# Sixteen experts in blocks of 64 seats, two at a time on column tiles in single precision, with the overflow in twelve items of 32 seats

### Which function is being tuned?

```python
g_idx = jnp.argmax(t @ w_rg + b_rg, axis=-1)                 # one of 4 groups per token
e_sel = (t @ w_re + b_re) of that group                      # 4 experts per group
top_v, top_i = lax.top_k(e_sel, 2)                           # two experts per token
gate = softmax(top_v) * softmax(group logits)[g_idx]
for e in range(16):
    he = jax.nn.silu(t @ w_gate[e]) * (t @ w_up[e])          # 1024 -> 512
    y = y + gate[:, e:e + 1] * (he @ w_down[e])              # 512 -> 1024
```

### What does the change do?

Seats are now given by expert: 64 for each of the 16 experts (eight blocks of two experts), and assignments above 64 go to up to twelve items of 32 seats (three blocks of four items), which are given to the crowded experts as the data need them. A block's two experts (or four items) are computed by matmuls on separate column tiles of 64 (or 32) columns, each with its own weights, directly in float32 from the loaded slots: the high and low parts of the weights, and of the hidden values, are no longer made. The weights of items come in half units of 0.5 MB into eight places of their own; the load of an item that isn't assigned is skipped at run time, while the item's matmuls run in any case. The overflow half steps stand among the main ones. Routing ranks tokens by expert instead of by group; the gather comes in three chunks, of which two lie inside the experts' stage; each block's result is scattered as soon as it is there (11 blocks instead of 5).

```diff
-BLOCKS = N_GROUPS + 1
-ROOM = 128 * BLOCKS
-PAIRS = BLOCKS * PER_GROUP
-MOE_HIGHS = 4
-GATHERS = 20
+SEATS = 64
+MAIN_PAIRS = EXPERTS // 2
+ITEM_SEATS = 32
+OVER_ITEMS = 12
+QUADS = OVER_ITEMS // 4
+BLOCKS = MAIN_PAIRS + QUADS
+MAIN_ROOM, OVER_ROOM = EXPERTS * SEATS, OVER_ITEMS * ITEM_SEATS
+ROOM = MAIN_ROOM + OVER_ROOM
+GATHER_CHUNKS = ((0, 512), (512, 1024), (MAIN_ROOM, ROOM))
+GATHERS = len(GATHER_CHUNKS) * KT
+OVER_SETS = 2
...
+        for p in range(MAIN_PAIRS):
+            whole(p, "gate")
             if p:
-                self.units += [(p - 1, "down", half) for half in range(2)]
-        self.units += [(PAIRS - 1, "down", half) for half in range(2)]
-        self.at = {u: n for n, u in enumerate(self.units)}
-
-    def highs_beside(self, p):
-
-        after = self.first_of[p + 1] + MOE_HIGHS if p + 1 < PAIRS else len(self.units)
-        return list(range(self.first_of[p] + MOE_HIGHS, after))
-
-
-GATHER_ON_ACT = [n < 8 or n in (16, 17) for n in range(GATHERS)]
-GATHER_BANKS = 7
+                half_step(*waiting.pop(0))
+            else:
+                self.steps.append(("gather", 1, 0))
+            whole(p, "up")
+            if p % 2:
+                half_step(*waiting.pop(0))
+            if p:
+                whole(p - 1, "down")
+            else:
+                self.steps += [("gather", 2, 0), ("spread", 0, 0)]
+            self.steps.append(("turn", p, 0))
+            if p:
+                half_step(*waiting.pop(0))
+        assert not waiting
+        whole(MAIN_PAIRS - 1, "down")
+        self.steps += behind
...
+    def over(n):
+        _, part, item, row = moe.sets[n]
+        if n >= OVER_SETS:
+            sp.wait_ge(s.over_used.sem, s.over_used.at(0, n - OVER_SETS + 1))
+        for i in range(4):
+            if item + i not in experts:
+                experts[item + i] = sp.value_load(m.assigned[0:1, item + i:item + i + 1], min_val=0, max_val=EXPERTS - 1)
+            place = 4 * (n % OVER_SETS) + i
+            src = units[bass.ds(experts[item + i] * 6 + row, 1), :, 1024 * part:1024 * part + 1024].rearrange("u p n -> p (u n)")
+            sp.dma_start(m.over_slots[place], src, cond=assigned > item + i, bounds_check="skip_entire_dma").then_inc(m.landed_over[n % OVER_SETS].sem, 16)
...
+    for overflow, n in moe.loads:
+        if overflow:
+            if assigned is None:
+                sp.wait_ge(s.overflow_known.sem, 1)
+                assigned = sp.value_load(m.assigned[0:1, OVER_ITEMS:OVER_ITEMS + 1], min_val=0, max_val=OVER_ITEMS)
+            over(n)
         else:
-            if overflowing is None:
-                sp.wait_ge(s.overflow_known.sem, 1)
...
+    pe.wait_ge(s.selected.sem, 1)
+    before, whole, hot = m.counting[:, 0, :], m.counting[:, 1, :], m.selected
+    nc.tensor.matmul(m.ranks[:, 0, :], before, hot[:, 0, :], start=True, stop=True)
+    nc.tensor.matmul(m.ranks[:, 1, :], whole, hot[:, 0, :], start=True, stop=False)
+    nc.tensor.matmul(m.ranks[:, 1, :], before, hot[:, 1, :], start=False, stop=True)
+    nc.tensor.matmul(m.crowd, whole, hot[:, 0, :], start=True, stop=False)
+    tick(nc.tensor.matmul(m.crowd, whole, hot[:, 1, :], start=False, stop=True), s.ranked)
     pe.wait_ge(s.placed.sem, 1)
     pe.wait_ge(s.h2_high.sem, 2)
-    for n in range(GATHERS):
-        if n == 8:
-            pe.wait_ge(s.h2_low.sem, 2)
-        bank = m.gather_bank(n)
-        if n >= GATHER_BANKS:
-            done, count = m.gather_read(n - GATHER_BANKS)
-            pe.wait_ge(done.sem, count)
-        elif n >= GEMM_BANKS:
-            pe.wait_ge(s.h2_low.sem, 1 if n < GEMM_BANKS + 2 else 2)
-        tiles = [(n // KT, n % KT, 0, slice(0, 512))] if n < 16 else [((n - 16) // 2, 4 * (n % 2) + i, 128 * i, slice(512, ROOM)) for i in range(4)]
-        for part, k, at, places in tiles:
-            rows = (m.h2t_high, m.h2t_low)[part]
-            for b in range(2):
-                ins = nc.tensor.matmul(bank[:, at:at + places.stop - places.start], rows[:, b, 128 * k:128 * k + 128], m.place[:, b, places],
-                                       start=(b == 0), stop=(b == 1))
-        tick(ins, s.gathered)
+    for n in range(3):
+        gather_part(nc, m, n, 0)
+    pe.wait_ge(s.h2_low.sem, 2)
+    for n in range(3):
+        gather_part(nc, m, n, 1).then_inc(s.gathered.sem, 1)
+    for n in range(3, KT):
+        if n == KT - 1:
+            gather_wait(pe, m, 3)
+        gather_part(nc, m, n, 0)
+        gather_part(nc, m, n, 1).then_inc(s.gathered.sem, 1)
...
+def gather_part(nc, m, n, part):
+    first_seat, end = GATHER_CHUNKS[n // KT]
+    k = n % KT
+    rows = (m.h2t_high, m.h2t_low)[part]
+    for b in range(2):
+        ins = nc.tensor.matmul(m.gather_bank(n)[:, 0:end - first_seat], rows[:, b, 128 * k:128 * k + 128], m.place[:, b, first_seat:end],
+                               start=(part + b == 0), stop=(part + b == 2))
+    return ins
...
-        for i, (a, b) in enumerate(((0, 0), (0, 1), (1, 0))):
-            ins = nc.tensor.matmul(out, x[a], w[b], start=first and i == 0, stop=last and i == 2, **kw)
-        return ins
-
-    def weights(n):
-        return m.moe_high[n % MOE_HIGHS], m.slots_low[n % SLOTS]
-
-    def wide(p, kind, out):
-
-        block = p // PER_GROUP
-        for half in range(2):
-            n = moe.at[p, kind, half]
-            low_ready(n)
-            high, low = weights(n)
-            for k in range(4):
-                at = 512 * k
-                ins = product(out, [m.slotted(block, part)[:, 4 * half + k, :] for part in range(2)],
-                              (high[:, at:at + 512], low[:, at:at + 512]), half + k == 0, half * k == 3)
-            ins.then_inc(s.gemm_moe.sem, 1)
-
...
+    def wide_main(p, kind, half):
+        chunk_read(p // 4)
+        out = bank_free(kind, p) if half == 0 else m.expert_bank(kind, p, 0)
+        n = moe.main_at[p, kind, half]
+        w = [landed(n), landed(n + 1)]
+        for k in range(4):
+            for e in range(2):
+                rows = slice(64 * e, 64 * e + 64)
+                ins = nc.tensor.matmul(out[rows, :], m.seated(p)[:, 4 * half + k, rows], w[e][:, 512 * k:512 * k + 512],
+                                       start=(half + k == 0), stop=(half * k == 3), skip_group_check=True)
+                if k == 3:
+                    ins.then_inc(s.gemm_moe.sem, 1)
+    def wide_over(block, kind, half):
+        chunk_read(2)
+        out = bank_free(kind, block) if half == 0 else m.expert_bank(kind, block, 0)
+        n = moe.over_at[block, kind, half]
+        for part in range(2):
+            w = landed_over(n + part)
+            for k in range(2):
+                for i in range(4):
+                    rows = slice(32 * i, 32 * i + 32)
+                    ins = nc.tensor.matmul(out[rows, :], m.seated(block)[:, 4 * half + 2 * part + k, rows], w[i][:, 512 * k:512 * k + 512],
+                                           start=(half + part + k == 0), stop=(half * part * k == 1), skip_group_check=True)
+            ins.then_inc(s.over_used.sem, 1)
...
+    def down_main(p, half):
+        outs = [bank_free("down", p, part) if half == 0 else m.expert_bank("down", p, part) for part in range(2)]
+        if half == 0:
+            pe.wait_ge(s.turned_read.sem, moe.nth("turn", p) + 1)
+        n = moe.main_at[p, "down", half]
+        w = [landed(n), landed(n + 1)]
+        for k in range(2):
+            for cols in range(2):
+                for e in range(2):
+                    rows, at = slice(64 * e, 64 * e + 64), 1024 * k + 512 * cols
+                    ins = nc.tensor.matmul(outs[cols][rows, :], m.hid_turned(p)[:, 2 * half + k, rows], w[e][:, at:at + 512],
+                                           start=(half + k == 0), stop=(half * k == 1), skip_group_check=True)
+                    if k * cols:
+                        ins.then_inc(s.gemm_moe.sem, 1)
...
+        for k in range(2):
+            w = landed_over(n + k)
+            for cols in range(2):
+                for i in range(4):
+                    rows = slice(32 * i, 32 * i + 32)
+                    ins = nc.tensor.matmul(outs[cols][rows, :], m.hid_turned(block)[:, 2 * half + k, rows], w[i][:, 512 * cols:512 * cols + 512],
+                                           start=(half + k == 0), stop=(half * k == 1), skip_group_check=True)
+            ins.then_inc(s.over_used.sem, 1)
+    def scatter(block):
+        order = [b for b, _ in moe.order_of["scatter"]]
+        n = order.index(block)
+        pe.wait_ge(s.rows_low.sem, s.rows_low.at(0, moe.nth("down", block) + 1))
+        if n == 0:
+            pe.wait_ge(s.place_t_ready.sem, s.place_t_ready.at(0, 1))
+        for t in range(KT):
             for part in range(2):
-                ins = nc.tensor.matmul(out, m.slotted_rows(block, part)[:, 128 * t:128 * t + 128], m.place_t[:, block, :],
-                                       start=(block + part + t % 2 == 0), stop=(block == BLOCKS - 1 and part == 1), skip_group_check=True)
```

(277 more changed lines are left out.)

323 lines of the change are left out of this document (144 added, 179 removed).

### What did one profiled run look like?

The page is one execution under the profiler, slowest core; times in us unless marked ns, Lnnn a source line. Parts: engine busy times, 40 slices in busy tenths (PEclk is TensorE's granted clock), DMA queues, the critical chain, the costliest instruction groups (busy, mean ns, idle before and its releaser), DMA issues.

```text
span 2275.0 us, 39328 instructions
## 1 busy us (share of the span) xinstructions
PE 2177.7 (96%) x17046; PEld 2044.5 (90%) x17046; DVE 1570.2 (69%) x1943; ACT 1185.1 (52%) x1408; POOL 0.2 (0%) x4
## 2 busy tenths in 40 slices
PE   6978999999899999999998999799999999998997
PEld 6867888888799999999998999799899999998997
DVE  8976899999695677445556764786676446656764
ACT  3554577777443644435755444453644446755442
POOL 0000000000000000000000000000000000000000
PEclk9998999999999999999999999899999999999999
DMA  8573699999354544434243544344444443343552
GB/s 343 179 259 117 254 373 372 371 367 367 137 180 144 193 149 167 147 140 159 101 143 128 184 164 152 143 172 169 168 167 167 148 156 141 112 168 139 187 183 84
DMA packets 64317, 432.14 MB, mean 190 GB/s; under 512 B 7792, under 2 KB 11024, under 8 KB 13712
## 3 DMA queue, kind: packets, MB, share of 16 engines
q1 hardware_dynamic: 64144, 429.61, 51.9%
HBM read 428.50 MB, written 1.08 MB: 189 GB/s over the span
## 4 chain that ended last, share of the span: by engine, by line
PE 90%; DVE 6%; ACT 2%; issue 1%; DMA 0%; SPq 0%; ACTq 0%; DVEq 0%
PE banks L1862 63%; PE banks L1880 10%; PE quad L1880 5%; PE quad L552 1%; PE single L565 1%; PE quad L516 1%; PE quad L452 1%; DVE slot_rounded L998 1%; DVE area_y L2359 1%; PE quad L555 1%; PE quad L500 1%; PE quad L540 1%; PE single L1563 1%; DVE slot_rounded L2393 0%; ACT area_y_rounded L650 0%
## 5 line engine op out<-in xcount | busy, mean ns | idle before, releaser
L1862 PE MATMUL banks<-spare_rounded,slot_rounded 128*128 128x272 f32 (+1 forms) x2176 | 623.9, 287 | 0.0
L1862 PE MATMUL banks<-spare_rounded,area_y_rounded 128*128 128x272 f32 (+1 forms) x1504 | 438.5, 292 | 15.9 <-DVE hn_rounded L987 13.9
L1862 PE MATMUL banks<-area_x_rounded,slot_rounded 128*128 128x272 f32 (+1 forms) x1568 | 447.0, 285 | 0.0
L1862 PE MATMUL banks<-hn_rounded,area_y_rounded 128*128 128x272 f32 (+1 forms) x1504 | 431.9, 287 | 0.0
L1862 PEld LDWEIGHTS banks<-spare_rounded,slot_rounded 128*128 128x128 f32 x2176 | 412.6, 190 | 0.0
L998 DVE TENSOR_TENSOR slot_rounded<-slot,area_y_rounded 128x2048 fp32r<-128x2048 f32 x118 | 269.5, 2289 | 161.0 <-ACT area_y_rounded L650 161.0
L1862 PEld LDWEIGHTS banks<-spare_rounded,area_y_rounded 128*128 128x128 f32 x1504 | 285.6, 190 | 18.3 <-DVE hn_rounded L987 14.7
L1862 PEld LDWEIGHTS banks<-area_x_rounded,slot_rounded 128*128 128x128 f32 x1568 | 296.8, 189 | 0.0
L1862 PEld LDWEIGHTS banks<-hn_rounded,area_y_rounded 128*128 128x128 f32 x1504 | 285.3, 190 | 0.1
L650 ACT ACTIVATE area_y_rounded<-slot 128x2048 fp32r<-128x2048 f32 x118 | 223.7, 1906 | 32.8 <-PE banks L1862 32.8
L998 DVE TENSOR_TENSOR slot_rounded<-slot,area_x_rounded 128x2048 fp32r<-128x2048 f32 x52 | 119.0, 2292 | 93.4 <-ACT area_x_rounded L650 93.3
(11 more groups left out here) (556 smaller groups left out, 5053.2 us busy)
## 6 DMA issues: line engine op xcount, KB each, us to landing
slot<-in_units_second SPq DMA_DIRECT2D x236, 1024.0 KB, 4.8
slot<-in_units_moe SPq DMA_DIRECT2D x100, 1024.0 KB, 5.1
slot<-in_units_first SPq DMA_DIRECT2D x32, 1024.0 KB, 5.9
spare<-in_units_moe SPq DMA_DIRECT2D x20, 1024.0 KB, 5.5
spare<-in_units_first SPq DMA_DIRECT2D x6, 1024.0 KB, 5.2
slot<-in_units_second SPq DMA_DIRECT2D x8, 768.0 KB, 4.2
merged<-acs_rows SPq DMA_DIRECT2D x4, 544.0 KB, 5.3
slot<-in_units_first SPq DMA_DIRECT2D x2, 576.0 KB, 3.9
```

Source lines behind the costliest of these rows:

```text
L1862: ins = nc.tensor.matmul(out, weights[w], x[a], start=start and i == 0, stop=stop and i == 2, **kw)
```

### What were the times without the change?

| what | value |
|---|---|
| time, median of 3 runs (lowest to highest) | 2274.14 us (2273.76 to 2278.96) |
| profiled execution: span | 2275.0 us |
| mean granted TensorE clock, share of full speed | 0.980 |
| TensorE busy | 2177.7 us (96%) |
| VectorE busy | 1570.2 us (69%) |
| ScalarE busy | 1185.1 us (52%) |
| HBM read | 428.50 MB, 189 GB/s over the span |
| DMA of expert units (100 + 20 issues of 1024.0 KB) | 5.1 and 5.5 us from issue to landing |
| line 1862 (split products elsewhere), share of the chain that ended last | 63% |
| line 1880 (expert products), same | 10% into two of the banks, 5% into the four others |

### Did it help?

Change in run time: -2.7%.

The changed kernel takes 2216.49 us (median of 4 runs, 2214.84 to 2216.86); the kernel before took 2275.73 us (median of 4 runs, 2273.76 to 2278.96). The ratio is 0.9734, with a 95% interval of 0.9723 to 0.9746: faster by 2.7%. The profiled execution took 2216.61 us, with a span of 2214.8 us; its mean granted clock is 0.976 of full speed, against 0.980.

The account below looks back on a forecast made before the run. TensorE (272 us) and DMA (270 to 303 us) were taken as nearly level limits of the experts' stage, together 295 us. 355 - 295 - 3 for routing saves 57 us: 2217 us, between 2180 and 2268.

Parts of the forecast that it names:

- That TensorE sets the stage before the change: Experts' stage before: TensorE never idle, 1440 rounded products at 0.22 us; DMA also near its limit, 373 GB/s at 0.98.
- The price of a float32 matmul: Experts' products: one more float32 matmul of 256 columns costs 0.44 us, so one of 512 about 0.87.
- Two and four tiles overlap in full: Column tiles in the experts' stage: 192 pairs take 167 us, 72 quartets 63 us; without overlap some 270 us slower.
- The work in the stage: 272 us predicted: TensorE in the experts' stage: main blocks 167, overflow 63, gathers 13, scatters 21, transposes and seats' spreading 8 us.
- DMA: two items of twelve were guessed, none is loaded: Expert weight loads: 96 MB plus two assigned items of 6 MB, 113 million bytes, 270 us at 418 GB/s, 303 at 373.
- The stage was to start 3 us later: Ahead of the experts' stage: the longer routing costs 3 us.
- The sum: Whole kernel: stage from 355 to 295 us, less 3 us for routing, saves 57 us.

### Why was the prediction right: the overlap of the tiles carried it, and a wrong guess on the data didn't matter?

**The main cause, as shown.** The experts' stage shrank from 355.8 to 299.0 us because TensorE, which set its pace before and sets it still, has less to do. Before, 20 pairs of block and expert took 1440 rounded products of 512 columns, one every 0.229 us, some 330 us. Now 16 experts take 384 direct float32 matmuls, which run two at a time on column tiles, 0.86 us a pair, 168 us in all; the overflow blocks add 64 us and the scatters 23. Without the overlap those 384 matmuls alone would take about 330 us, an estimate from 0.86 us each, so nothing would be gained before the overflow is added. That the overlap is the cause was shown by putting nearly all matmuls of the second expert of each pair on the tile of the first: they then cost 0.86 us each, and the kernel took 2350.4 us (one run), 73 us more than the kernel before beside it (2277.22 us). That fewer bytes are not the cause was shown in the kernel before the change: with nearly half of the expert bytes and of the splitting left out it took 0.9996 of its time (0.9986 to 1.0007).

**That TensorE sets the stage before the change.** Right, though the trace alone did not decide it: DMA stood at a share of 0.98 there, and 25 MB less at 373 GB/s would have explained the gain as well (67 us). The hint was that another stretch of the same trace moved 418 GB/s; the run of the kernel before with the loads halved settled it.

**The price of a float32 matmul.** It was read from two stretches of the trace (two more records of 256 columns cost 0.44 us) as 0.87 us for 512 columns. Measured: 0.86 us. This is 3.8 times a rounded product's 0.229 us (24 of them in 5.50 us). The Trainium skill, "FP8 and Floating Point Precision", section "TensorE Precision Notes", says that true FP32 takes four passes through the array; the trace comes near it, with 3.8.

**Two and four tiles overlap in full.** It was inferred from a stretch with four tiles of small matmuls (0.014 us a record). Right: 24 gate, up and down steps at 7.02 us are 168 us (167 predicted), and 18 overflow half steps at 3.57 us are 64 (63 predicted). The Trainium skill, "TensorE: Matmul & The Clock Gate", section "Part 3: Packing small matmuls — row/col tiling", gives about 4 ns between the starts of neighbouring tiles. The starts here lie 0 to 20 ns apart. The same section gives a speedup of 3.07 for four row tiles and of 2.38 for three column tiles, at 512 columns. Sixteen matmuls of 0.86 us in 3.57 us on four column tiles are a speedup of 3.85, so for this stream of work the measured figure holds.

**The work in the stage: 272 us predicted.** This term was too small: TensorE was busy for 287.5 us. Main blocks, overflow blocks, scatters and gathers come to 270 (168 + 64 + 23 + 15) and were predicted as 264 (167 + 63 + 21 + 13); the rest took about 17 us instead of 8. About 13 of these are transposes and the seats' spreading with the gates; some 3 us are work at half clock, of which the prediction said nothing: one block's gate took 8.59 us instead of 7.02 (granted clock 0.54 from 270.6 to 274 us), and one overflow step 4.90 us instead of 3.57 (0.50 from 509.9 to 512.5 us). Idle were 11.5 us. Predicted with everything: 295; measured: 299.0. That these two are so near is partly luck. The prediction put 23 us on top of TensorE's work for a DMA limit nearly as high, first waits and a tail; in the trace what lies above 272 us is 15.5 us more work and 11.5 us of idle time, of which waits for weights are 1.9 us.

**DMA: two items of twelve were guessed, none is loaded.** This step missed. The bytes show 96 units and no item, 100.7 MB instead of 113 MB. It did no harm, because TensorE does the items' matmuls in any case and those 64 us, not the bytes, set the stage. How far DMA lies behind was measured by shortening the overflow matmuls to 64 of their 512 columns: 54 us of TensorE's work went, the kernel gained 29 us (2187.3 us), and then DMA ran at 402 GB/s with a share of 0.99. An estimate from this: two items would bring 12.6 MB, 31 us at 402 GB/s, about as much as this distance. So the two limits would be level with two items, as the prediction took them; with none, loading half of the main units' bytes gained 7 us (2209.35 us), and the waits for weights that this removed were 1.9 us.

**The stage was to start 3 us later.** This step missed. It started 5.3 us earlier, 1.7 of them already at about 180 us, ahead of the routing. The longer routing was weighed, but not the gathers, of which only one chunk of three is left ahead of the experts (the other two take 14.7 us inside the stage). How much earlier it starts is uncertain, as the granted clock differed too: in the other runs with the same routing the stage starts between 231.1 and 234.2 us, and with the old routing and half of the bytes it starts at 233.5 us instead of 237.1, with a clock of 1.00 from 224 to 228 us instead of 0.50.

**The sum.** A gain of 57 us was predicted, and 60.2 us lie between the two spans: the stage was 4 us longer than predicted (299 instead of 295), it started 5.3 us earlier instead of 3 us later, and what follows it, of which nothing had been predicted, took 1.9 us more. That the total came out so close owes something to these terms, which go opposite ways.

### What carries over to other kernels?

A busy share of 0.98 on DMA beside a TensorE that never idles doesn't say which of them sets the pace: compare the GB/s with the best stretch of the same trace, or halve the bytes and time it. A direct float32 matmul costs nearly four rounded ones, but it replaces three of them and all of the splitting, and it pays where the rows are few enough for two experts to share the columns of the array; without that sharing the kernel was 73 us slower than before the change. Work for capacity that the data don't use is not free: the skipped loads cost nothing that was seen, but their matmuls held 64 us of TensorE. Leaving out 54 of these gained 29 us, and then TensorE waited for weights for 21.9 us.

### What did the runs show of the hardware that was not expected?

- Column tiles overlap over some distance in the instruction stream. In a run with four matmuls of one tile ahead of four of another, instead of in turn, about two matmuls still overlapped (the second tile's first record started at 278.84 us, three records of the first tile started later, up to 280.12), so this order cost 44 us, where 140 had been expected. The Trainium skill, "TensorE: Matmul & The Clock Gate", section "Part 3: Packing small matmuls — row/col tiling", states that matmuls start in strict program order; for the records of float32 matmuls on different column tiles this trace shows otherwise.
- The HBM row of the profile's page counts loads that are skipped at run time: it rose by 50.45 MB while the queue moved 25.05 MB less, and the difference is the 75.5 MB of the skipped items.
- A stretch of DMA in the chain of waits is not TensorE's idle time: 6.90 us in the chain stood beside 0.58 us of idling. In the whole stage such pieces were 15 us and TensorE's waits for weights 1.9 us; halving the bytes gained 7 us, in which the granted clock had a part.
